# Recurrence of a delta-rule mixer: three chunks interleaved step by step, crossed and straight products side by side, one bank per step

**Profiler page.** How to read it: one execution, slowest core, us unless ns; L and a number is a source line. 1 busy time by engine, 2 the same in 40 slices (tenths; PEclk the granted TensorE clock), 3 DMA queues, 4 the chain that set the end, 5 groups by cost and what they waited for, 6 DMA issues and landing times.

```text
span 1785.5 us, 38701 instructions
## 1 busy us (share of the span) xinstructions
PE 1647.6 (92%) x16039; PEld 1538.3 (86%) x16039; DVE 1124.8 (63%) x1752; ACT 821.5 (46%) x1437; POOL 344.2 (19%) x361
## 2 busy tenths in 40 slices
PE   7777999999999788878789999999999978999998
PEld 7764899999999667777777999999999965599998
DVE  7965577657765568923435766556665688567653
ACT  6465654554444357422223544444444433555442
POOL 1502211121111224521302211111111213021100
PEclk9886999999999897979987999999999986589999
DMA  7530365655555433300001555555555421046563
GB/s 245 157 126 1 105 184 185 192 180 168 169 178 178 127 95 102 122 18 4 4 26 48 169 177 175 177 166 178 178 182 178 144 72 36 1 138 192 186 193 119
DMA packets 67711, 235.39 MB, mean 132 GB/s; under 512 B 8272, under 2 KB 11472, under 8 KB 67536
## 3 DMA queue, kind: packets, MB, share of 16 engines
q1 hardware_dynamic: 66096, 231.29, 41.2%
q10 hardware_dynamic: 1440, 1.62, 0.4%
HBM read 230.79 MB, written 1.05 MB: 130 GB/s over the span
## 4 chain that ended last, share of the span: by engine, by line
PE 79%; DVE 10%; issue 6%; ACT 3%; POOL 1%; DMA 1%; DVEq 0%; POOLq 0%; ACTq 0%; SPq 0%
PE ps L456 78%; DVE w_lo L1686 2%; PE ps L464 1%; DVE xraw L2069 1%; DVE cacc L1812 1%; ACT sR L1335 1%; POOL sq L2529 0%; DVE wk L2353 0%; DVE kkT L2135 0%; DVE t L2350 0%; DVE xs_lo L2074 0%; DVE hn L2057 0%; DMA w_raw<-w_dram 0%; ACT w_hi L1175 0%; ACT ptR L1376 0%
## 5 line engine op out<-in xcount | busy, mean ns | idle before, releaser
L1686 DVE TENSOR_TENSOR w_lo<-w_raw,w_hi 128x1024 fp32r<-128x1024 f32 x434 | 597.5, 1381 | 74.8 <-ACT w_hi L1175 74.7
L1175 ACT ACTIVATE w_hi<-w_raw 128x1024 fp32r<-128x1024 f32 x434 | 455.9, 1051 | 204.6 <-PE ps L456 192.2
L456 PE MATMUL ps<-x_hi,w_hi 128*128 128x272 f32 (+1 forms) x1800 | 525.1, 292 | 11.5 <-DVE w_lo L1686 11.4
L456 PE MATMUL ps<-x_hi,w_lo 128*128 128x272 f32 (+1 forms) x1800 | 521.2, 290 | 0.0
L456 PE MATMUL ps<-x_lo,w_hi 128*128 128x272 f32 (+1 forms) x1800 | 520.0, 289 | 0.0
L456 PEld LDWEIGHTS ps<-x_hi,w_hi 128*128 128x128 f32 x1800 | 345.5, 192 | 17.2 <-DVE w_lo L1686 12.0
L456 PEld LDWEIGHTS ps<-x_lo,w_hi 128*128 128x128 f32 x1800 | 345.1, 192 | 0.4
L456 PEld LDWEIGHTS ps<-x_hi,w_lo 128*128 128x128 f32 x1800 | 345.4, 192 | 0.0
L456 PE MATMUL ps<-f_prod_hi,w_lo 128*128 128x272 f32 (+1 forms) x880 | 251.0, 285 | 0.0
L456 PE MATMUL ps<-f_prod_hi,w_hi 128*128 128x272 f32 (+1 forms) x880 | 250.8, 285 | 0.0
L456 PE MATMUL ps<-f_prod_lo,w_hi 128*128 128x272 f32 (+1 forms) x880 | 250.2, 284 | 0.0
(11 more groups left out here) (405 smaller groups left out, 2568.6 us busy)
## 6 DMA issues: line engine op xcount, KB each, us to landing
w_raw<-w_dram SPq DMA_DIRECT2D x434, 512.0 KB, 3.6
h<-x_dram SPq DMA_DIRECT2D x4, 256.0 KB, 5.2
out_dram<-h SPq DMA_DIRECT2D x1, 1024.0 KB, 4.7
cs<-consts_dram SPq DMA_DIRECT2D x1, 704.0 KB, 7.4
cs<-consts_dram SPq DMA_DIRECT2D x1, 436.0 KB, 9.3
cs<-consts_dram ACTq DMA_DIRECT2D x1, 424.0 KB, 3.2
cs<-consts_dram SPq DMA_DIRECT2D x1, 384.0 KB, 3.1
Xc<-kcT ACTq DMA_DIRECT2D x2, 128.0 KB, 6.1
```

Of the source, the lines that this page charges most:

```text
L456: return pe.matmul(o, lhsT, rhs, start=start, stop=stop)
L1175: act.activation(hi_at(n), raw_at(n), ACT.Copy).then_inc(s_hi, 1)
L1686: dve.tensor_tensor(lo_at(n), raw_at(n), hi_at(n).bitcast(F32), ALU.subtract).then_inc(s_lo, 1)
```

**Old kernel.**

- time, median of 3 runs: 1789.1 us (1785.84 to 1789.22)
- the profiled execution: 1787.26 us, span 1785.5 us
- TensorE matmul busy: 1647.6 us, 92% of the span, 16,039 records
- VectorE busy: 1124.8 us, 63%
- ScalarE busy: 821.5 us, 46%
- GpSimd busy: 344.2 us, 19%
- chain that ended last: TensorE 79%, VectorE 10%, issue 6%, ScalarE 3%

**Reference program.**

```python
def wkv7_scan(r, w, k, v, a, b):
    def step(S, inp):
        r_t, w_t, k_t, v_t, a_t, b_t = inp
        sa = jnp.einsum("bhij,bhj->bhi", S, a_t)
        S = S * w_t[:, :, None, :] + sa[..., None] * b_t[:, :, None, :] + v_t[..., None] * k_t[:, :, None, :]
        y = jnp.einsum("bhij,bhj->bhi", S, r_t)
        return S, y
    S0 = jnp.zeros((B, H, N, N), jnp.float32)
    _, ys = lax.scan(step, S0, xs)      # xs: r, w, k, v, -kk, kk * a, one step per position
```

**Change tried.** Each step becomes a triple (wait, one product, end), so that two steps can be issued product by product: `beside` pairs a crossed step (rows of one half of the array to columns of the other half) with a straight one, and `alone` issues one step. The halves of a step are joined: all 16 heads go to one bank, with one wait and one eviction of 512 columns. The Gram, token and first steps of chunk c + 1 are spread between the levels of chunk c, next to the serial steps of chunk c - 1; at the start, chunk 1 goes ahead of chunk 0. The identity is added when VectorE evicts `first` (both results), where before it was added to the operand; ScalarE no longer evicts one of them. Chunk 0 has masks of its own, and GpSimd makes the masks in a new order. The core of the diff (the remaining steps are rewritten in the same form as `off_diagonal`):

```diff
+MASKS = [(1, 0)] + [(0, l) for l in range(3)] + [(1, l) for l in range(1, 5)] + [(c, l) for c in range(2, NW) for l in range(5)]
...
+        LTs = [v3(alloc(sK, f"LTs{lv}", KT * 16)[:, :], KT) for lv in LEVELS[0:3]]
+        BRs = v3(alloc(sK, "BRs", KT * 16)[:, :], KT)
...
+            def alone(step):
+                ready, one, over = step
+                ready()
+                for k, hf in heads:
+                    i = one(k, hf)
+                over(i)
+
+            def beside(crossed, straight):
+                crossed[0]()
+                straight[0]()
+                for k, hf in heads:
+                    i, j = crossed[1](k, hf), straight[1](k, hf)
+                crossed[2](i)
+                straight[2](j)
+
+            def gram_step(name, c, x, y, crossed):
                 t0, n = W0[c], WS[c]
-                if c == 0:
-                    pe.wait_ge(s_fr, KT)
-                    pe.wait_ge(s_fa, KT)
-                    pe.wait_ge(s_fk, KT)
-                    pe.wait_ge(*taken["rv", KT - 1])
-                    pe.wait_ge(*taken["g1a"])
-                    pe.wait_ge(*taken["g1b"])
-                b0, b1 = opened(), opened()
-                for k, hf in heads:
-                    x = aT[chans(hf), k, t0:t0 + n]
-                    mm(b0.ap[lanes(c, 1 - hf), k * 64:k * 64 + n], x, kkT[chans(hf), k, t0:t0 + n])
-                    i = mm(b1.ap[lanes(c, hf), k * 64:k * 64 + n], x, rT[chans(hf), k, t0:t0 + n])
-                ends(i, ("br", c))
-                closed(b0, ("br0", c))
-                closed(b1, ("br1", c))
-                for name, y in (("kr0", kkT), ("kr1", rT)):
-                    b = opened()
-                    for k, hf in heads:
-                        i = mm(b.ap[lanes(c, 1 - hf), k * 64:k * 64 + n], kT[chans(hf), k, t0:t0 + n],
-                               y[chans(hf), k, t0:t0 + n])
+                b = opened()
+
+                def ready():
+                    pass
+
+                def one(k, hf):
+                    return mm(b.ap[lanes(c, 1 - hf if crossed else hf), pair_at(k, n)], x[chans(hf), k, t0:t0 + n], y[chans(hf), k, t0:t0 + n])
+
+                def over(i):
                     ends(i, (name, c))
                     closed(b, (name, c))
-
-            def tokens(c):
+                return ready, one, over
+
+            def br0(c):
+                return gram_step("br0", c, aT, kkT, True)
+
...
             def off_diagonal(c, l):
                 n = WS[c]
-                for kb in range(2):
-                    b = opened()
+                b = opened()
+
+                def ready():
                     pe.wait_ge(s_lt, masked(c, l))
-                    pe.wait_ge(*(taken["dd", c, l - 1, kb] if l else taken["d0", c]))
-                    for k, hf in heads[8 * kb:8 * kb + 8]:
-                        i = mm(b.ap[lanes(c, hf), k % 4 * 64:k % 4 * 64 + n], LT[l][lanes(c, 1 - hf), k, 0:n],
-                               DL[c % 2][lanes(c, 1 - hf), k, 0:n])
-                    ends(i, ("z", c, l, kb))
-                    closed(b, ("z", c, l, kb))
+                    pe.wait_ge(*(taken["dd", c, l - 1] if l else taken["d0", c]))
+
+                def one(k, hf):
+                    return mm(b.ap[lanes(c, hf), pair_at(k, n)], mask_of(c, l)[lanes(c, 1 - hf), k, 0:n], DL[c % 2][lanes(c, 1 - hf), k, 0:n])
+
+                def over(i):
+                    ends(i, ("z", c, l))
+                    closed(b, ("z", c, l))
+                return ready, one, over
 
             def doubled(c, l):
                 n, last = WS[c], l + 1 == levels(c)
-                for kb in range(2):
-                    b1 = opened()
-                    b0 = None if last else opened()
-                    pe.wait_ge(*taken["z", c, l, kb])
-                    pe.wait_ge(*(taken["dt", c, l - 1, kb] if l else taken["dt0", c]))
-                    for k, hf in heads[8 * kb:8 * kb + 8]:
-                        o = slice(k % 4 * 64, k % 4 * 64 + n)
-                        z, d = ZZ[c % 2][lanes(c, hf), k, 0:n], DT[c % 3][lanes(c, hf), k, 0:n]
-                        if not last:
-                            mm(b0.ap[lanes(c, 1 - hf), o], d, z)
-                        i = mm(b1.ap[lanes(c, hf), o], z, d)
-                    ends(i, ("dz", c, l, kb))
-                    closed(b1, ("dt", c, l, kb))
+                b1 = opened()
+                b0 = None if last else opened()
+                pe.wait_ge(*taken["z", c, l])
+                pe.wait_ge(*(taken["dt", c, l - 1] if l else taken["dt0", c]))
+                for k, hf in heads:
+                    z, d = ZZ[c % 2][lanes(c, hf), k, 0:n], DT[c % 3][lanes(c, hf), k, 0:n]
                     if not last:
-                        closed(b0, ("dd", c, l, kb))
+                        mm(b0.ap[lanes(c, 1 - hf), pair_at(k, n)], d, z)
+                    i = mm(b1.ap[lanes(c, hf), pair_at(k, n)], z, d)
+                ends(i, ("dz", c, l))
+                closed(b1, ("dt", c, l))
+                if not last:
+                    closed(b0, ("dd", c, l))
 
...
             pe.wait_ge(s_con[2], 16)
-            gram(0)
-            gram(1)
-            tokens(0)
-            tokens(1)
+            pe.wait_ge(s_fr, KT)
+            pe.wait_ge(s_fa, KT)
+            pe.wait_ge(s_fk, KT)
+            pe.wait_ge(*taken["rv", KT - 1])
+            pe.wait_ge(*taken["g1a"])
+            pe.wait_ge(*taken["g1b"])
+            beside(br0(1), br1(1))
+            beside(br0(0), br1(0))
+            beside(kr0(1), tok_b(1))
+            beside(kr0(0), tok_b(0))
+            first(1)
             first(0)
-            first(1)
+            alone(tok_v(0))
+            alone(tok_k(0))
             for l in range(3):
-                off_diagonal(0, l)
-                off_diagonal(1, l)
+                alone(off_diagonal(1, l))
+                alone(off_diagonal(0, l))
+                if l == 0:
+                    alone(tok_v(1))
                 if l == 1:
-                    values(0)
+                    alone(values(0))
+                if l == 2:
+                    alone(kr1(0))
+                doubled(1, l)
                 doubled(0, l)
-                doubled(1, l)
-            fill(0)
-            off_diagonal(1, 3)
-            updates(0)
+                if l == 0:
+                    alone(kr1(1))
+                if l == 1:
+                    alone(tok_k(1))
+            alone(fill_result(0))
+            alone(fill_state(0))
+            beside(off_diagonal(1, 3), updates(0))
+            beside(br0(2), br1(2))
             doubled(1, 3)
-            off_diagonal(1, 4)
-            state(0)
+            beside(kr0(2), tok_b(2))
+            beside(off_diagonal(1, 4), state(0))
+            first(2)
+            beside(tok_v(2), result(0))
             doubled(1, 4)
-            result(0)
-            values(1)
+            alone(values(1))
+            alone(kr1(2))
+            alone(tok_k(2))
+            alone(values(2))
             for c in range(2, NW):
-                gram(c)
-                tokens(c)
-                fill(c - 1)
-                first(c)
-                off_diagonal(c, 0)
-                from_state(c - 1)
+                new = c + 1 < NW
+                beside(off_diagonal(c, 0), from_state(c - 1))
+                alone(fill_result(c - 1))
                 doubled(c, 0)
-                off_diagonal(c, 1)
-                keep(c - 1)
-                updates(c - 1)
+                if new:
+                    beside(br0(c + 1), br1(c + 1))
+                beside(off_diagonal(c, 1), updates(c - 1))
+                alone(fill_state(c - 1))
                 doubled(c, 1)
-                off_diagonal(c, 2)
-                state(c - 1)
+                if new:
+                    beside(kr0(c + 1), tok_b(c + 1))
+                beside(off_diagonal(c, 2), keep_state(c - 1))
+                if new:
+                    beside(kr1(c + 1), keep_result(c - 1))
+                else:
+                    beside(fill_result(c), keep_result(c - 1))
                 doubled(c, 2)
-                off_diagonal(c, 3)
-                result(c - 1)
+                if new:
+                    beside(tok_k(c + 1), state(c - 1))
+                else:
+                    alone(state(c - 1))
+                beside(off_diagonal(c, 3), result(c - 1))
+                if new:
+                    alone(tok_v(c + 1))
                 doubled(c, 3)
-                off_diagonal(c, 4)
-                values(c)
+                if new:
+                    first(c + 1)
+                    alone(off_diagonal(c, 4))
+                    alone(values(c + 1))
+                else:
+                    beside(off_diagonal(c, 4), from_state(c))
+                    alone(keep_result(c))
                 doubled(c, 4)
-            fill(NW - 1)
-            from_state(NW - 1)
-            keep(NW - 1)
-            updates(NW - 1)
-            result(NW - 1)
```

(286 more changed lines are left out.)

88 lines of the change are left out of this document (23 added, 65 removed).

**Predicted.** The prediction took TensorE's record stream with its stops to bound the recurrence: 4,736 records x 29.9 ns = 141.6 us. Closing waits would save 152.3 - 141.6 = 10.7 us, so it forecast 1778 us, range 1768 to 1789.

**Effect.** Slower: a run takes 0.96% more time than it did.

The changed kernel took 1807.1 us against 1789.2 us for the kernel before: a ratio of 1.0096, 95% interval 1.0072 to 1.0120. The profiled execution has a span of 1804.6 us. The forecast was 1778 us, faster; the change made the kernel slower.

What follows compares the result with a forecast made beforehand.

Steps and rivals of the forecast that it cites:

- The stage was priced at 29.9 ns: Recurrence on TensorE: without waits, its 4,736 matmul records need 29.9 ns each, 141.6 us in place of 152.3 us.
- the waits inside the chunks: Recurrence: another chunk's 32 to 64 records between step and reader close these, with most of the tail, for 10.7 us.
- the tail after the last chunk: End of the recurrence: most of its waits were expected to close, counted within the 10.7 us.
- side by side issue of equal-width steps: Recurrence: issuing crossed and straight products side by side should not lower the 141.6 us; Gram products already run so, no faster.
- The strongest way to a slower kernel: Stops already hidden behind waits; whole-bank evictions cost 20 levels 0.3 us each, giving 1795 us; slower overall had chance 0.08.
- The clock: Start of the recurrence, 780 to 800 us, granted clock 0.58: could give some microseconds more, counted as upside only.

**Why the prediction was wrong.**

The main cause of the slowdown: in three places the change issues products of the 16-wide first chunk alternately with products of a 64-wide chunk, and where the weight-tile size changes, the next product starts only about a product's length after the one before, 0.25 us at the full clock and 0.36 to 0.40 us at half. With 31 changes in each pair the three took 33.0 us; with only these pairs taken apart the same steps took 7.6 us, and the kernel 1779.7 us, faster than the 1790.2 us that the kernel before took beside it. With the same pairs mixed by four products at a time they took 10.5 us and the kernel 1781.2 us. One such pair put into the kernel before cost it 12 us. The traces show the price of a change, not what the array does meanwhile. The Trainium skill, "TensorEngine Tiling (Array Packing)", section "Tiling Modes", Key Properties, states: "Mode switching requires drain". If a 16-row tile next to a 64-row one is such a switch, the runs agree: a change cost 0.27 us on average with 31 of them in a pair and 0.14 us with 7.

Point by point:

- The stage was priced at 29.9 ns for each of its 4,736 records, 141.6 us in all, a rate read where all tiles are 64 wide. This is the step that failed. For equal tiles the rate held, some 3.8 us from one burst of some 126 records to the next, 30 ns each; in the mixed pairs a record cost 33.0 us / 192 = 172 ns. The missing term is 25 us: the stage took 173.3 us with the pairs mixed and 147.8 us with them apart, 31.2 ns per record.
- That the waits inside the chunks would close and bring 10.7 us: right in direction, and not shown as the cause. With the mixed pairs taken apart the kernel is 0.51% faster than before (0.29 to 0.73%), 1779.7 us against a forecast of 1778. Its profiled stage shortened by 4.5 us (152.3 to 147.8), and the two profiled executions differ by about as much, 1783.88 against 1787.26 us; that execution lies 4.2 us above its kernel's median. With no two steps side by side the stage took 143.9 us, 8.4 less than before. How much of this is closed waits, and how much a higher granted clock (0.76 and 0.83 from 780 to 800 us, where the kernel before had 0.58), no run separates.
- That the tail after the last chunk would mostly close: not so; the change opened gaps there. In the changed kernel the last 12.7 us (932.16, the read of the last intermediate product, to 944.81) alternate single steps of TensorE with single reads, and in that stretch TensorE stands still at four of them, 3.4 us in all. In the kernel before, with its steps cut in halves, the chain has no such read from 896 us to the end of the last step at 919.20.
- That side by side issue of equal-width steps brings nothing: right in the time, and for a reason that the prediction had wrong. It held that the Gram products are issued side by side already and run no faster. In the kernel before they do run faster where two steps are side by side (four records in 0.06 us from 848.11 to 848.57, where 32 records of a single step take 1.07 us, 0.13 for four), and part of the burst that the prediction read (125 records in 3.01 us) is single steps. In the changed kernel too the bursts are shorter (126 records in 2.28 us against 120 in 2.85 us), but the stops between them grow (1.72 us against 0.77 us). With every pair issued one step after the other the kernel took 1780.1 us, no different from 1779.7.
- The strongest way to a slower kernel was said to be whole-bank evictions lengthening each level by 0.3 us. They were not it: with whole-bank evictions kept and only the mixed pairs apart, the kernel is faster than before, and between 860 and 880 us the changed kernel passed 724 records where the one before passed 599, both at the full clock. Only in the tail do such reads show, with the 3.4 us above.
- The clock was counted as upside, and for 780 to 800 us it was one: granted at 0.78 after 0.58. In the mixed stretch it was lost again, 0.59 to 0.69 from 800 to 860 us. It adds to the price, since a product starts 0.36 to 0.40 us after the one before instead of 0.25, but it is not the cause: the pair that began at the full clock was already slow there, and with the pairs taken apart the clock still fell to 0.50, for some 6 us, with the three pairs at 7.6 us.

**What to carry to other kernels.**

Before two streams of small products are interleaved, set their weight-tile shapes side by side: here equal shapes interleaved at no cost, and unequal ones, product by product, paid about a product's length at every change, so issue such streams in blocks. Blocks of four products took 10.5 us where whole steps took 7.6, a difference that the time of the kernel no longer shows (1781.2 against 1779.7 us). Where a step had nothing beside it, as at the end of the stage, the joined halves left TensorE waiting for their reads, 3.4 us in all. A TensorE that is busy 95% of a stretch can be at half its pace; the count of records in the stretch tells it, the busy share does not.

**What the runs showed of the hardware.**

The stops after some 126 matmul records, for which the profile knows no releaser, set the pace of the stage's steady part in the kernels of the new order: 3.8 us from burst to burst at the full clock, whether the burst took 2.3 or 2.9 us. Where TensorE itself took longer, there was none: with no pair side by side, 744 records passed in 23.09 us without a stop, 31 ns each, the clock at one half for part of it. Dividing the 2.08 MB of the profile's larger instruction queue by its 127 packets gives 16.4 KB each, and the program's 16,039 matmul and 16,039 weight-load records by the same 127 give 253, which is one burst of 126 of both kinds. So the stream of instructions, one packet per burst, is the likely limit; this was read from the profiles, which do not say whose queue it is, and not tested by a run. The Trainium skill, "Runtime: NRT & Kernel Launch", section "Instruction fetch mechanics", tells of blocks of 256 instructions that are fetched ahead and calls the crossing mostly hidden; if these stops are that crossing, it is not hidden in this stage, where a record of a burst takes some 20 ns and the stops measure 0.7 to 1.7 us.
